# Another order of the query groups in both stick-breaking attention layers

**Profiler page.** The page is one execution under the profiler, slowest core; times in us unless marked ns, Lnnn a source line. Parts: engine busy times, 40 slices in busy tenths (PEclk is TensorE's granted clock), DMA queues, the critical chain, the costliest instruction groups (busy, mean ns, idle before and its releaser), DMA issues.

```text
span 2257.9 us, 36527 instructions; the slowest of 8 cores (2251.3 to 2257.9 us)
## 1 busy us (share of the span) xinstructions
PE 2030.6 (90%) x9460; PEld 911.2 (40%) x9460; DVE 1612.1 (71%) x2238; ACT 855.3 (38%) x1583; POOL 964.0 (43%) x1150
## 2 busy tenths in 40 slices
PE   5999999999999999999999767888897887889896
PEld 2444444444444444444444222333343333334343
DVE  4777355764477644784554899999866999999865
ACT  3442033320333113331132444555544555555442
POOL 1231012310032100320110778897856788798851
PEclk9999999999999999999999888999999898999998
DMA  6787444765457644675434556798866777778874
GB/s 135 156 131 113 64 77 89 126 103 72 92 95 111 106 67 83 102 122 92 74 68 80 122 117 127 149 175 151 169 144 135 141 157 140 161 167 188 165 202 140
DMA packets 359477, 277.00 MB, mean 123 GB/s; under 512 B 306160, under 2 KB 308464, under 8 KB 358128
## 3 DMA queue, kind: packets, MB, share of 16 engines
q1 hardware_dynamic: 328960, 162.78, 33.6%
q0 software_dynamic: 30320, 111.88, 30.8%
HBM read 304.67 MB, written 29.36 MB: 148 GB/s over the span
## 4 chain that ended last, share of the span: by engine, by line
PE 61%; DVE 16%; issue 9%; POOL 6%; DMA 3%; ACT 3%; SPq 1%; DVEq 1%; POOLq 0%; ACTq 0%
PE ps L699 10%; PE ps L757 9%; PE ps L734 8%; PE ps L740 7%; PE ps L862 5%; PE ps L770 5%; DVE BP L1259 3%; POOL HTO L1456 3%; PE ps L877 3%; PE ps L826 2%; DVE BP L1263 2%; PE ps L793 2%; DVE BP L1256 2%; PE ps L844 2%; PE ps L891 2%
## 5 line engine op out<-in xcount | busy, mean ns | idle before, releaser
L1456 POOL TENSOR_TENSOR HTO<-BP 128x512 bf16<-128x512 f32 (+1 forms) x480 | 428.3, 907 | 179.6 <-DVE BP L1256 109.8
L1028 ACT ACTIVATE ps<-ps 128x512 f32<-128x512 f32 (+3 forms) x640 | 318.6, 519 | 325.1 <-PE ps L826 322.2
L1344 POOL DMA_DIRECT2D RING<-wts x176 | 96.2, 548 | 795.6 <-PE ps L757 210.8
L1259 DVE TENSOR_TENSOR_SCAN BP<-ps,BP,CST 128x512 f32<-128x512 f32 x256 | 315.4, 1270 | 14.4 <-ACT ps L1028 9.0
L826 PE MATMUL ps<-XK,MISC 128*128 128x512 bf16 (+3 forms) x640 | 214.9, 370 | 120.2 <-DVE BP L1259 60.7
L862 PE MATMUL ps<-HTA,RING 128*128 128x512 bf16 x1024 | 271.0, 402 | 12.3 <-DVE HTA L1091 9.3
L757 PE MATMUL ps<-XK,RING 128*128 128x512 bf16 x1024 | 226.4, 383 | 11.2 <-DVE XK L1197 11.2
L1256 DVE TENSOR_TENSOR_SCAN BP<-ps,CST 128x512 f32<-128x512 f32 (+3 forms) x256 | 196.8, 809 | 34.9 <-ACT ps L1028 34.1
L1372 POOL TENSOR_TENSOR SQQ<-SQQ 128x512 f32<-128x512 f32 x126 | 161.6, 1283 | 108.3 <-ACT SQQ L957 107.4
L844 PE MATMUL ps<-AT_ALL,GV 128*128 128x512 bf16 (+3 forms) x640 | 167.0, 378 | 29.7 <-DMA AT_ALL<-HTO 14.2
L826 PEld LDWEIGHTS ps<-XK,MISC 128*128 128x128 bf16 x640 | 65.0, 102 | 258.9 <-issue 220.4
(11 more groups left out here) (115 smaller groups left out, 3192.9 us busy)
## 6 DMA issues: line engine op xcount, KB each, us to landing
RING<-wts POOLq DMA_DIRECT2D x144, 512.0 KB, 5.8
RING<-wb SPq DMA_DIRECT2D x96, 512.0 KB, 4.5
wb<-wts POOLq DMA_DIRECT2D x40, 512.0 KB, 7.9
RING<-wb SPq DMA_DIRECT2D x61, 320.0 KB, 4.0
RING<-wts POOLq DMA_DIRECT2D x32, 320.0 KB, 4.2
y<-H SPq DMA_DIRECT2D x32, 256.0 KB, 2.9
AT_ALL<-HTO SPq DMA_TRANSPOSE x288, 3.2
H<-x SPq DMA_DIRECT2D x8, 512.0 KB, 16.0
```

Source lines behind the costliest of these rows:

```text
L1028: act.activation(out=z, in_=z, func=AF.Sigmoid, scale=-float(SCALE)).then_inc(*done("sn_made", u))
L1259: dve.tensor_tensor_scan(out=P3[:, ii, 0:512][:, ::-1], data0=PS[u % Z_RING][:, :], data1=MASK, initial=P3[:, ii, 512:513], op0=ALU.mult, ...
L1456: pool.tensor_tensor(out=AA[u % (2 * AA_PAIRS)][:, c0:], in0=before, in1=left, op=ALU.subtract).then_inc(*done("a_made", u))
```

**Starting point.**

- time, median of 3 runs: 2257.61 us
- profiled execution, span of the slowest core: 2257.9 us
- spans of the 8 cores: 2251.3 to 2257.9 us
- TensorE busy: 2030.6 us, 90%
- VectorE busy: 1612.1 us, 71%
- GpSimd busy: 964.0 us, 43%
- ScalarE busy: 855.3 us, 38%
- granted TensorE clock, two dies: 0.960 and 0.959

**Computes.**

```python
# i = 2, 3; k_sh and v_sh come from the residual stream after layer 1
hn = rmsnorm(h, norm_g[i])
q, gate = split(hn @ b_w_in[i - 2], 2)
for blk in range(2048 // 128):                 # query blocks of 128
    z = q[blk] @ k[:k_end].T / sqrt(128)       # 8 heads of 128
    # causal: keys before the query
    suffix = sum of log_sigmoid(-z) over the keys between s and t
    a = exp(log_sigmoid(z) + suffix)
    o[blk] = a @ v[:k_end]
h = h + (o * silu(gate)) @ b_w_out[i - 2]
h = h + sigmoid(h @ ple_gate_w[i]) * (p[i] @ ple_w[i])
# after layer 3
return rmsnorm(h, final_g)
```

**Patch.** The phases of both layers take the groups 0, 3, 1, 2, that is 4, 1, 3 and 2 chunks of keys. The other lines keep names consistent: the norms of the attention phases and the final norms follow the phase's group, and the stores of the result carry the number of their norm. The planner is the same and runs on the new sequence, so all engines' orders of the attention part are made anew.

```diff
+GROUPS = (0, 3, 1, 2)
...
 def group(b):
-    return b % 4
+    return GROUPS[b % 4]
...
 def norm_group(n):
 
-    return n % 4
+    return n % 4 if n < NB0 else group(n - NB0)
...
             if n >= NB0 + 4:
-                act.wait_ge(*ple_made(n - NB0 - 4 if n < NF0 else 4 + g, k))
+                act.wait_ge(*ple_made(n - NB0 - 4 if n < NF0 else n - NF0 + 4, k))
...
-        def store(g, k):
-            sp.wait_ge(*at("hn_made", NF0 + g, k))
-            c0 = g * 4096 + k * 512
+        def store(n, k):
+            sp.wait_ge(*at("hn_made", n, k))
+            c0 = norm_group(n) * 4096 + k * 512
             sp.dma_start(out=y_d[:, c0:c0 + 512], in_=H[:, c0:c0 + 512]) \
-                .then_inc(*done("y", g, k, by=16))
+                .then_inc(*done("y", n, k, by=16))
...
-        sp.wait_ge(*at("y", 3, 7))
+        sp.wait_ge(*at("y", NF0 + 3, 7))
```

More of the change, by code:

```diff
@@ L1521, in load_unit @@
             load(load_of[key])
-        def store_normed(n, k):
-            store(n - NF0, k)
-        does = {"turn": turn, "load": load_unit, "store": store_normed}
+        does = {"turn": turn, "load": load_unit, "store": store}
         sp.wait_ge(*at("wb", n_wb - 1))
```

**After the run.** Slower: a run takes 0.54% more time than it did.

On the same chip, in interleaved runs, the kernel with the new order takes 1.0054 times the time of the kernel before, with a 95% interval of 1.0036 to 1.0072. On 2257.6 us that is 12.2 us, or about 2270 us; three of its seven runs took 2270.17, 2270.31 and 2272.34 us.

The account below looks back on a forecast made before the run. VectorE was taken to bound phases with three or four chunks, TensorE the one-chunk phase. 2257.6 us plus 13.8 for moved idleness minus 8 given back made 2263.4 us; predicted 2263, between 2245 and 2280.

Parts of the forecast that it names:

- the sum: Whole kernel: 2257.6 + 13.8 - 8 = 2263.4 us, with a chance of 0.55 for slower.
- The idleness of VectorE as a price: One-chunk phases: VectorE idles 40.3 us in the middle, 26.5 us at the end; moving the last layer's inside costs 13.8 us.
- where the final norms go: Last layer: final norms leave the hole at its end and fall into the full three- and two-chunk phases.
- What comes back: New neighbours of the moved phases give back an estimated 8 us.
- the gap between the two lightest phases: 1600 to 1640 us: VectorE idles 5.1 us between two phases that crowd TensorE; part of the 8 us given back.
- query products done early: Some query products move into the slack of a four-chunk phase; part of the 8 us given back.
- The strongest way to the other side: Separated light phases borrow slack from heavy neighbours: about 20 of 66.8 us idleness go, about 2243 us; chance of faster 0.27.
- the heavy phases: Three- or four-chunk phases: bound by VectorE, busy 36 to 40 of 40 us, with TensorE at 25 to 34.
- The tail: After the last value product: 40 us or more of output, gate and norm work, which stays.

**Why the prediction was right, and which of its steps were not.**

**What was forecast, and what came.** Slower was forecast, by 5.8 us in the sum, at 2263 us with a range of 2245 to 2280. Measured was a ratio of 1.0054 (1.0036 to 1.0072), 12.2 us, about 2270 us. Direction and range held; the sum was half of what came. In what follows a phase is one group of 512 queries in one layer, with four, three, two or one chunks of 512 keys; its time runs from its first scan to its last, and the stall behind it until the first scan of the next phase. Times of phases are medians over the cores.

**The main cause.** The loss lies in the last attention layer, where the work of the final norms now falls into a three-chunk phase that VectorE already fills. With the new order in the first layer alone the kernel took 1.0009 times (0.9984 to 1.0033) the time of before; with it in both, 1.0054. Up to its last scan the last layer went from 470.3 to 480.4 us, the first from 472.4 to 474.6. Over all kernels that were run, with work left out or moved in some, the seven with the new order in the last layer have 477.6 to 483.3 us for it and the four with the old order 468.4 to 470.6. Inside the last layer the three-chunk phase grew from 123.4 to 134.4 us, and of these 11.0 us 9.2 lie in its second and third head. VectorE there, core 2 of the new kernel, has eight scalings of the first final norm (L1092) woven between its scans; columns are start us, us, engine, line and operation, with idle time before in brackets:

```profile
1999.30 0.72 DVE L1092 SCALAR_TENSOR_TENSOR H<-H,VEC,ps 128x512 f32<-128x512 f32 x1
1999.94 1.27 DVE L1260 TENSOR_TENSOR_SCAN BP<-ps,BP,CST 128x512 f32<-128x512 f32 x1
2001.13 0.72 DVE L1092 SCALAR_TENSOR_TENSOR H<-H,VEC,ps 128x512 f32<-128x512 f32 x1
2001.77 1.27 DVE L1260 TENSOR_TENSOR_SCAN BP<-ps,BP,CST 128x512 f32<-128x512 f32 x1
...
2016.35 2.94 DVE L1257 TENSOR_TENSOR_SCAN BP<-ps,CST 128x512 f32<-128x512 f32 x4
2021.78 2.46 DVE L1260 TENSOR_TENSOR_SCAN BP<-ps,BP,CST 128x512 f32<-128x512 f32 x2 [2.49 <-POOL HTO L1457]
```

In the old kernel the same place of the three-chunk phase has scans back to back, and a shorter wait at the start of the third head:

```profile
1917.25 4.78 DVE L1259 TENSOR_TENSOR_SCAN BP<-ps,BP,CST 128x512 f32<-128x512 f32 x4
...
1929.05 2.93 DVE L1256 TENSOR_TENSOR_SCAN BP<-ps,CST 128x512 f32<-128x512 f32 x4
1933.31 4.81 DVE L1259 TENSOR_TENSOR_SCAN BP<-ps,BP,CST 128x512 f32<-128x512 f32 x4 [1.33 <-POOL HTO L1456]
```

Each scaling moves the next scan's start by about 0.65 us (1999.30 to 1999.94), eight of them by 5.2 us. The spreads and means of two norms that fall here move them by 2 us, one longer wait by 1.2 us, and one more gate product of VectorE by 0.6 us: 9.0 us, which is what the two heads grew by on this core (31.9 to 40.9 us).

**Why the same scalings were cheaper before.** The old order had this norm in the last layer's two-chunk phase and the second norm's scalings in its one-chunk phase; the new order has the two in the three- and the two-chunk phase. Set against the phases of the same length in the first layer, the two phases with the scalings are 1.3 and 1.5 us longer in the old order and 7.8 and 4.2 us longer in the new. In the old two-chunk phase the second and third heads took 8.3 us more than in the first layer (28.4 against 20.1), but the five heads behind them 8.5 us less (53.3 against 61.8). Only part of that is delay won back. One of those five heads of the first layer holds the mean and the spread of a norm and takes 15.6 us; in the new order's first layer, without them, it takes 10.4 and the five heads take 56.7 us, so 3.4 us are left. In the new three-chunk phase VectorE is busy 129.7 of 134.8 us; against the first layer the two heads take 9.0 us more and the five behind them 2.2 less. This comparison shows where the time stays. That a phase with room takes up the delay (TensorE works 84.3 of 91.9 us in the old two-chunk phase, VectorE 48.3 of 69.3 in the old one-chunk phase) is read from busy times and not shown.

**How far the cause is proven.** That the reordered last layer loses, and in which heads, is shown. That VectorE's work alone loses it is refuted: with the scalings of the first two final norms cut to 8 of 512 columns, every engine's order kept, the new order took 1.0060 times (1.0048 to 1.0072) the time of before, and with the squares' sums that GpSimd adds in the same two heads cut as well, 1.0069 (1.0056 to 1.0083). Those two heads still took 39.3 us in sum, against 40.3. Core 2 in the old kernel, in the new one, and in the new one with scalings and sums cut; columns are stretch and length, busy us and instructions of TensorE, its weight loads, VectorE, ScalarE and GpSimd, then TensorE's granted clock, the DMA engines' busy share and GB/s:

```profile
1913.20:1945.10 31.90, 29.53 (x131) 12.28 (x129) 30.57 (x35) 17.88 (x36) 22.94 (x28) 0.95 0.80 153
```
```profile
1994.10:2035.00 40.90, 32.88 (x140) 13.92 (x141) 38.41 (x48) 22.33 (x44) 33.94 (x37) 0.92 0.86 196
```
```profile
2002.40:2041.60 39.20, 32.20 (x144) 13.92 (x142) 34.47 (x48) 22.35 (x44) 26.72 (x37) 0.96 0.92 204
```

VectorE's busy time grew with the two heads, by 7.8 of 9.0 us. Cutting 3.9 us of it brought back 1.7 us, and VectorE's idle time rose from 2.5 to 4.7 us: it waits 1.56 and 2.75 us for scores that stand in TensorE's order behind value products and a whole block of query products. Head by head, with the scalings alone cut, the second head, which holds them, fell from 22.3 to 18.6 us, and the third, which holds none, grew from 18.0 to 20.6 (medians). With only the squares' sums moved, one instead of six of them in the second head, that head kept its 22.3 us. So the scalings do lengthen the head they stand in, and the next head takes most of what cutting them wins. TensorE, busy 32 of 39 to 41 us, does not hold these heads by its work. So the loss belongs to both, the busy time and the planned orders: the orders were planned with these scalings in place. Whether a plan made without them would be short was not tried, and so the share of each stays open.

**The idleness of VectorE as a price.** The prediction priced the one-chunk phases by VectorE's idle time, 40.3 us inside and 26.5 us at the end, a difference of 13.8 us. This step was wrong as a reading; that its number came close to the 11.2 us below is luck. The one-chunk phases did not grow: 66.9 and 68.4 us of scans before, 67.5 and 67.0 after. TensorE is busy 63.7 of 67.2 us in them, and VectorE's holes in them cost nothing that these times show. What the step named rightly is where the final norms go: they left holes and entered full phases. In the trace that is the last layer's scans, 452.3 us before and 463.5 after, 11.2 us more.

**The stalls, which the sum left out.** This is the term that the sum put at nothing. The old order stalls 12.2, 14.7 and 12.5 us behind its short phases, 39.4 us in all, and the new one 18.6, 12.0 and 14.1, 44.7 us. Of the 5.3 us, about 4 come from a constant of the planner: it releases the squares of the next norm 6 us apart from 30 us on, which does not fit into a one-chunk phase of 67 us. With 3 us steps the stall fell from 18.6 to 14.3 us, the first layer as a whole from 474.6 to 471.4, and the kernel took 1.0032 times (1.0020 to 1.0044) the time of before. Its interval overlaps that of the new order, 1.0036 to 1.0072. A stall also starts the next phase on a slower TensorE: at its end in the new kernel, core 1, sixteen query and gate products took 5.30 us after 3.16 us of idleness, where eight took 1.89 us in a full phase.

```profile
1414.20:1481.40 67.20, 63.70 (x315) 29.86 (x314) 43.02 (x64) 30.77 (x66) 40.51 (x53) 1.00 0.66 166
1481.40:1500.10 18.70, 9.79 (x36) 3.70 (x34) 7.50 (x12) 1.91 (x4) 4.18 (x7) 0.73 0.43 64
```
```profile
1493.77 5.30 PE L863 MATMUL ps<-HTA,RING 128*128 128x512 bf16 x16 [3.16 <-DVE HTA L1092]
...
1514.07 1.89 PE L863 MATMUL ps<-HTA,RING 128*128 128x512 bf16 x8
```
```profile
1493.70:1499.10 5.40, 5.33 (x17) 2.12 (x18) 0.00 (x0) 0.59 (x1) 0.00 (x0) 0.68 0.00 0
```

The granted clock stands third from the right: 1.00 in the one-chunk phase, 0.73 in the stall, and 0.68 in the stretch of the sixteen products.

**What comes back.** Forecast were 8 us, from the gap between the two lightest phases and from query products done early. The first layer's scans took 446.2 us before and 441.3 after, most of it in the two-chunk phase (90.6 to 86.9), and the small stalls fell from 6.6 to 5.2 us: 6.3 us. The term had about the right size, but by luck. The gap did not shrink: the stall behind the first layer's two-chunk phase was 12.2 us and is 12.0. The gain lies inside that phase, in its sixth head, 15.6 us before and 10.4 after. There VectorE waited for the reciprocal roots of a norm and then spread them, work that now stands in another head:

```profile
1605.29 2.46 DVE L1070 TENSOR_TENSOR SQQ<-CSTF,RST 128x512 f32<-128x512 f32 x1 [1.46 <-POOL RST L1376]
```

The strongest way to the other side, 20 us borrowed from heavy neighbours, did not happen: the one-chunk phases kept their length, 66.9 and 68.4 us before and 67.5 and 67.0 after. The forecast had read the heavy phases as leaving TensorE 6 us or more of every 40; they do not everywhere, as a stretch of the old kernel's first three-chunk phase shows. Whether that is why nothing was borrowed is not shown.

```profile
1480.00:1520.00 40.00, 38.22 (x176) 16.13 (x173) 40.00 (x44) 22.19 (x44) 37.11 (x41) 1.00 0.93 179
```

**The tail.** It was forecast to stay and did, 58.5 us before and 57.6 after.

**The ledger.** Last layer's scans +11.2, stalls behind short phases +5.3, first layer's scans -4.9, small stalls -1.4: 10.2 us, against 13.8 - 8 = 5.8 forecast and 12.2 measured. These are sums of medians; the two layers taken whole give 10.1 and 2.2 us, the tail -0.9. The missing term is the stalls.

**The limit that VectorE sets.** A full scan takes 1.27 us, where a scaling of the same 512 columns takes 0.72 and a sum 0.66. The Trainium skill says in "DVE: opcode table, instruction layouts, handler registers and perf-mode slots", section "6. Datapath and trigger behaviour", that the built-in scan runs at half throughput; these durations agree in kind.

**What to carry to other kernels.**

An idle engine inside a phase that another engine holds is no price; measure a reordering by the length of each phase and the stall behind it, and look where the fillers (here the final norms) land, since the same eight scalings, some 5 us of VectorE, stood here in phases 1.3 and 1.5 us longer than their like in one order, and in one 7.8 us longer in the other, where VectorE was full. Where a planner fixes the orders, constants tuned for one sequence (a spacing of 6 us) can stop fitting in another, and leaving out work under a frozen order measures the order as much as the work.

**What was not expected.**

Cutting 8 us of VectorE's work (sixteen scalings from 0.72 to 0.22 us) and 8 us of GpSimd's from the new order, half of the first and all of the second in the two heads that had grown, moved those heads by 1.0 us and the kernel's time by nothing that can be measured (1.0069, 1.0056 to 1.0083, against 1.0054, 1.0036 to 1.0072). In the old order, cutting 8 us of VectorE's and 15 us of GpSimd's won 0.26% (0.9974, 0.9950 to 0.9997). Spreading the additions of squares over the phase, with nothing left out, did not help either (1.0073, 1.0059 to 1.0086), though it left four of the seven in those heads, and one instead of six in the longest.
